# Two blocks on one core: a drain written out by hand, values placed with scores, and a last token tile in two halves

## The diff under test

In the drain, one hand-written order replaces the two passes and the beginning of memory head 0. Six of that head's eight projections (`fill(0)` to `fill(5)`) stand between the last attention steps, one to a step, and the rest of head 0's small products follows; `fill(6)` and `fill(7)` come behind. Memory head 0 gets buffers of its own (`m_v0`, `m_kd0`, `m_c0` and others); the copies of its values and of `o` go from DVE to ACT.

```diff
+            h6, h7 = HD - 2, HD - 1
+            pe.wait_ge(DA["v"], HD)
+            fill(0)
+            scores(h7, 0, 1)
+            turn_probs(h6, NT - 1)
+            times_v(h6, NT - 2, 0)
+            pe.wait_ge(DA["zs"], HD)
+            fill(1)
...
+            fill(3)
+            spread_rows(odg_hi, odg_lo, DA["diag"], HD - 1, DA["spread"])
+            scores(h7, 3, 1)
+            turn_probs(h7, 2)
+            times_v(h7, 1, 1)
+            pe.wait_ge(ML["v"], 1)
+            fill(4)
+            turn_probs(h7, 3)
+            times_v(h7, 2, 1)
...
+            v_turn0(0, rb)
...
+            times_v(h7, 3, 1)
+            pe.wait_ge(ML["v"], 2)
+            fill(5)
+            pe.wait_ge(ML["qk"], 2)
+            for c in range(NT):
+                ch = slice(c * P, (c + 1) * P)
+                ins = pe.matmul(zz[:, 1, ch], m_kT[:, ch], m_qT[:, ch], start=True, stop=True)
+            ins.then_inc(ML["products"], 1)
...
+            pe.wait_ge(ML["ktok"], 1)
+            pe.wait_ge(ML["dmask"], 1)
+            for c, dst in enumerate((zz, tt, oo)):
...
+            pe.wait_ge(ML["state"], 1)
...
+            pe.wait_ge(ML["tanh_o"], 1)
+            fill(6, lambda: spread_rows(odg_hi, odg_lo, DA["diag"], HD, DA["spread"]))
+            pe.wait_ge(ML["tanh_o"], 2)
+            fill(7)
```

```diff
+                    if b < 3 and prev and not prev2:
+                        if b == 0:
+                            dve.wait_ge(G["step"], GATE_STEP["weights"])
+                        gate_rows(*((r_iw, g_iw), (r_mt, g_mt), (r_nm, g_nm))[b])
...
-            gate_rows()
```

```diff
                 if d == 0:
                     pe.wait_ge(MX["vtok"], pr + 1)
                     need(pe, MX["o"], pr)
+                pe.matmul(oo[:, 0, at], s_vmp[:, par, :], s_aTm[:], start=True, stop=False, skip_group_check=True)
                 for k in range(d + 1):
...
-                pe.matmul(oo[:, 0, at], s_vmp[:, par, :], s_aTm[:], start=False, stop=True,
-                          skip_group_check=True).then_inc(MX["pv"], 1)
...
                     if t % 2 == 0:
+                        if t < 4 and prev2:
+                            pair_values(p - 2, NT - 2 + t // 2, par)
+                        if t >= 4 and prev:
+                            pair_values(p - 1, t // 2 - 2, 1 - par)
                         if prev:
                             pair_scores(p - 1, t // 2, 1 - par)
...
-                    else:
-                        if t == 1 and prev2:
-                            pair_values(p - 2, NT - 1, par)
-                        if t > 1 and prev:
-                            pair_values(p - 1, t // 2 - 1, 1 - par)
```

```diff
+                    if last_halves and t == NT - 1:
+                        for nh in range(2):
+                            for j, k in enumerate(ks):
+                                slot, _ = weight_slot(n + j, 0, 0)
+                                ins = half_rows(pairs[t], nh, slot, hi, lo, k, slice(at + t * P, at + (t + 1) * P),
+                                                j == NSLOT - 1)
+                            ins.then_inc(last_halves, 1)
+                        return
...
+            pool.wait_ge(FF["last_sum"], 1)
+            eps(pool.tensor_scalar(n_ms[:, NT - 1:NT], n_ms[:, NT - 1:NT], EPS, None, ALU.add))
+            pool.wait_ge(FF["last_sum"], 2)
+            eps(pool.tensor_tensor(n_ms[:, NT - 1:NT], n_ms[:, NT - 1:NT], n_ms[:, 2 * NT - 1:2 * NT], ALU.add))
+            pool.tensor_tensor(n_rs[:, NT - 1:NT], n_ms[:, NT - 1:NT], half[:, 0:1], ALU.pow).then_inc(N["power1"], 1)
```

More of the change, by code:

```diff
@@ L425, in two_models @@
             "part kept whole added turned square1 sum1 mean1 power1 square2 sum2 mean2 power2 split".split())}
-        FF = sems("ffn", "half u conv gelu y yhi ylo")
+        FF = sems("ffn", "half u conv gelu y yhi ylo last last_sum last_gain")
         out_stored = sem("out_stored")
@@ L524, in _ @@
                 fetch(N_0 + k, 0, 0, w_down_2[0, k * P:(k + 1) * P, :].rearrange("p (m n) -> p m n", n=P))
-            for t in range(NT):
+            for t in range(NT - 1):
                 sp.wait_ge(N["residual"], 3 * NT + t + 1)
                 sp.dma_start(out[0, t * P:(t + 1) * P, :], h[:, t, :]).then_inc(out_stored, 16)
-            sp.wait_ge(out_stored, 16 * NT)
+            for nh in range(2):
+                w = slice(nh * (D // 2), (nh + 1) * (D // 2))
+                sp.wait_ge(N["residual"], 4 * NT + nh)
+                sp.dma_start(out[0, (NT - 1) * P:T, w], h[:, NT - 1, w]).then_inc(out_stored, 16)
+            sp.wait_ge(out_stored, 16 * (NT + 1))
         @block.gpsimd
@@ L733, in softmax, with square_o, round_head, head @@
                                    accum_out=lsum[:, c:c + 1]).then_inc(DA["exp"], 1)
[L735 to L748, removed]
+            def square_o(hd):
+                act.wait_ge(DA["pv"], (hd + 1) * NT)
+                act.activation(osq[:], oo[:, 0, :], ACT.Square).then_inc(DA["square"], 1)
+            def round_head(hd):
+                act.wait_ge(DA["y"], hd + 1)
+                act.activation(y_hi[:, bass.ds(hd, 1), :], ysb[:].unsqueeze(1), ACT.Copy).then_inc(DA["yhi"], 1)
+            def head(hd, par, prev=True, prev2=True):
                 for b in range(4):
@@ L795, in _, with taken, conv_tanh @@
                 head(i * 2 + 3, 1)
-            head(HD, 0, proj=False)
-            head(HD + 1, 1, proj=False, prev=False)
+            def taken(b):
+                finished(M_0 + b)
+                src = pj[:, (M_0 + b) % 2, :]
+                if b < 2:
+                    act.activation(m_cvin0[:, b, KW - 1:KW - 1 + T], src, ACT.Copy).then_inc(ML["conv_in"], 1)
+                elif b < 4:
+                    act.activation(m_vT0[:, b - 2, :], src, ACT.Copy).then_inc(ML["v"], 1)
+                else:
+                    act.activation(m_to0[:, b - 4, :], src, ACT.Tanh, scale=0.5).then_inc(ML["tanh_o"], 1)
+            def conv_tanh(c):
+                act.wait_ge(ML["conv"], c + 1)
+                act.activation(m_tcv[:, c, :], m_cvo[:, c, :], ACT.Tanh, scale=0.5).then_inc(ML["silu_t"], 1)
+            h6, h7 = HD - 2, HD - 1
+            softmax(h6, NT - 1)
+            split(M_0 + 3)
+            softmax(h7, 0)
+            taken(0)
+            split(M_0 + 4)
+            softmax(h7, 1)
+            taken(1)
+            square_o(h6)
+            split(M_0 + 5)
+            softmax(h7, 2)
+            taken(2)
+            split(M_0 + 6)
+            taken(3)
+            round_head(h6)
+            softmax(h7, 3)
+            split(M_0 + 7)
+            taken(4)
+            for v, src in enumerate((rb, aux)):
+                act.wait_ge(ML["vturned"], v + 1)
+                act.activation(m_v0[:, :, v * P:(v + 1) * P], src[:, 0, :].rearrange("p (c n) -> p c n", c=NT),
+                               ACT.Copy).then_inc(ML["vtok"], 1)
+            act.wait_ge(ML["spread"], 1)
+            for c in range(NT):
+                ins = act.activation(m_kd0[:, 1, c, :], zz[:, 0, c * P:(c + 1) * P], ACT.Exp, bias=acol[:, c, 0:1])
+            ins.then_inc(ML["dmask"], 1)
+            square_o(h7)
+            act.activation(o_sb[:], oo[:, 0, :], ACT.Copy).then_inc(DA["o"], 1)
+            conv_tanh(0)
+            conv_tanh(1)
+            split(M_0 + 8)
+            taken(5)
+            act.wait_ge(ML["spread"], 3)
+            act.activation(m_enm0[:], oo[:, 0, :], ACT.Exp, scale=-1.0).then_inc(ML["enm"], 1)
             def ml_tail(hd):
@@ L804, in ml_tail @@
                                    ACT.Copy).then_inc(ML["yhi"], 1)
[L806 to L848, removed]
@@ L1195, in _ @@
                 split(N_0 + k)
-            for t in range(NT):
+            for t in range(NT - 1):
                 sum_row(4, t)
+            for nh in range(2):
+                act.wait_ge(FF["last"], nh + 1)
+                if nh == 0:
+                    act.wait_ge(N["summed"], NT * 3 + NT - 2)
+                act.activation(scaled[4][:, (NT - 1) % 2, nh * 512:(nh + 1) * 512], rows_of[4][NT - 1][:, nh, :], ACT.Square,
+                               scale=D ** -0.5,
+                               accum_out=n_ms[:, NT - 1 + nh * NT:NT + nh * NT]).then_inc(FF["last_sum"], 1)
         @block.tensor
@@ L1273, in rows_product, with half_rows @@
                 return ins
+            def half_rows(dst, nh, slot, hi, lo, k, tok, stop):
+                w = slice(nh * (KD // 2), (nh + 1) * (KD // 2))
+                pe.matmul(dst[:, nh, :], hi[:, k, tok], w_hi[:, slot, w, :], start=False, stop=False)
+                pe.matmul(dst[:, nh, :], lo[:, k, tok], w_hi[:, slot, w, :], start=False, stop=False)
+                return pe.matmul(dst[:, nh, :], hi[:, k, tok], w_lo[:, slot, w, :], start=False, stop=stop)
             def turns(n, pairs, hi, lo, ks, at, start=False, stop=False, done=None, before=None, after=None,
-                      ready=None):
+                      ready=None, last_halves=None):
```

(245 more changed lines are left out.)

230 lines of the change are left out of this document (119 added, 111 removed).

## The computation

```python
# first block, layer 0: differential attention (8 heads) and a chunked linear memory (4 heads)
p = jnp.einsum('bsd,de->bse', h, w_in)
a = softmax(q0 @ k0) - lam * softmax(q1 @ k1);  o = a @ v          # diff_attention, per head
num = qk @ v + inter_w * (q @ C_prev);  den = sum(qk) + inter_w * (q @ n_prev)
h = num / max(abs(den), exp(-m_t))                                 # mlstm_chunkwise, per head
# first block, layer 1: gated spatial mixer
# second block: attention in head pairs beside a convolution branch, then a gated MLP
z = q @ k.T * scale
a = exp(log_beta + survive);  o = a @ v                            # stick_breaking_attention
h = h + rms_norm(mix, g_post_mix)
ffn = (gelu(conv(u)) * g) @ w_down
h = h + rms_norm(ffn, g_post_ffn)
```

## Baseline

| | before |
|---|---|
| median of 3 runs | 1992.64 us (1990.8 to 1994.12) |
| the profiled execution's own time | 1991.04 us |
| its span | 1989.3 us |
| PE busy | 1963.8 us, 99% of the span |
| DVE busy | 1057.6 us, 53% |
| ACT busy | 737.9 us, 37% |
| PE in the chain that ended last | 84%, and 13% of issue |

### One profiled run, no edit

The page is one execution under the profiler, slowest core; times in us unless marked ns, Lnnn a source line. Parts: engine busy times, 40 slices in busy tenths (PEclk is TensorE's granted clock), DMA queues, the critical chain, the costliest instruction groups (busy, mean ns, idle before and its releaser), DMA issues.

```text
span 1989.3 us, 30975 instructions
## 1 busy us (share of the span) xinstructions
PE 1963.8 (99%) x11928; PEld 1691.7 (85%) x11928; DVE 1057.6 (53%) x1618; ACT 737.9 (37%) x1158; POOL 64.8 (3%) x112
## 2 busy tenths in 40 slices
PE   8999998999999999999999999999999999999998
PEld 8777767888888888888899999999999799989886
DVE  5666766666525355552435555555576464444333
ACT  5433332333214233322335545555543243233222
POOL 2000000000002000000100000000000020000000
PEclk9999999999999999999999999999999999999999
DMA  6222211222232233323232222222222333323321
GB/s 174 75 64 74 63 53 53 80 76 71 84 112 96 85 96 88 91 85 117 77 104 75 75 75 75 70 79 65 75 67 83 96 86 94 96 84 95 106 96 53
DMA packets 244001, 167.24 MB, mean 84 GB/s; under 512 B 5293, under 2 KB 231701, under 8 KB 243910
## 3 DMA queue, kind: packets, MB, share of 16 engines
q1 hardware_dynamic: 242224, 160.98, 27.1%
q10 hardware_dynamic: 1286, 4.23, 0.7%
q0 software_dynamic: 400, 0.72, 0.1%
HBM read 163.81 MB, written 2.10 MB: 83 GB/s over the span
## 4 chain that ended last, share of the span: by engine, by line
PE 84%; issue 13%; DVE 1%; ACT 1%; DMA 1%; POOL 0%; SPq 0%; ACTq 0%; POOLq 0%; DVEq 0%
PE pj L1679 9%; PE pj L1681 9%; PE pj L1680 9%; PE pj L1214 6%; PE pj L1213 6%; PE pj L1215 6%; PE zz L1214 2%; PE zz L1213 2%; PE zz L1215 2%; PE zz L1270 2%; PE tr L1270 2%; PE zz L1272 2%; PE tr L1272 2%; PE tr L1271 2%; PE pj L1270 2%
## 5 line engine op out<-in xcount | busy, mean ns | idle before, releaser
L1998 DVE TENSOR_TENSOR w_lo<-raw,w_hi 128x1024 fp32r<-128x1024 f32 x299 | 365.3, 1222 | 297.3 <-ACT w_hi L635 292.6
L635 ACT ACTIVATE w_hi<-raw 128x1024 fp32r<-128x1024 f32 x299 | 314.6, 1053 | 214.4 <-PE tr L1272 140.0
L1679 PE MATMUL pj<-x_hi,w_hi 128*128 128x258 f32 (+1 forms) x1280 | 367.3, 287 | 0.0
L1680 PE MATMUL pj<-x_lo,w_hi 128*128 128x258 f32 (+1 forms) x1280 | 361.5, 282 | 0.0
L1681 PE MATMUL pj<-x_hi,w_lo 128*128 128x258 f32 (+1 forms) x1280 | 361.5, 282 | 0.0
L1213 PE MATMUL pj<-x_hi,w_hi 128*128 128x512 f32 x760 | 307.0, 404 | 0.0
L1214 PE MATMUL pj<-x_lo,w_hi 128*128 128x512 f32 x760 | 302.1, 397 | 0.0
L1215 PE MATMUL pj<-x_hi,w_lo 128*128 128x512 f32 x760 | 299.8, 394 | 0.0
L1680 PEld LDWEIGHTS pj<-x_lo,w_hi 128*128 128x128 f32 x1280 | 241.9, 189 | 0.8
L1679 PEld LDWEIGHTS pj<-x_hi,w_hi 128*128 128x128 f32 x1280 | 241.5, 189 | 1.1
L1681 PEld LDWEIGHTS pj<-x_hi,w_lo 128*128 128x128 f32 x1280 | 241.9, 189 | 0.0
(11 more groups left out here) (578 smaller groups left out, 3502.3 us busy)
## 6 DMA issues: line engine op xcount, KB each, us to landing
raw<-in_l_w_in_dram SPq DMA_DIRECT2D x113, 512.0 KB, 4.0
raw<-in_w_in_dram SPq DMA_DIRECT2D x64, 512.0 KB, 4.0
raw<-in_w_up_gate_dram SPq DMA_DIRECT2D x44, 512.0 KB, 3.8
raw<-in_l_w_out_dram SPq DMA_DIRECT2D x32, 512.0 KB, 3.3
raw<-in_w_down_dram SPq DMA_DIRECT2D x22, 512.0 KB, 3.3
raw<-in_w_proj_conv_dram SPq DMA_DIRECT2D x8, 512.0 KB, 3.7
raw<-in_w_proj_attn_dram SPq DMA_DIRECT2D x8, 512.0 KB, 3.7
raw<-in_w_out_dram SPq DMA_DIRECT2D x8, 512.0 KB, 3.4
```

Source lines behind the costliest of these rows:

```text
L635: act.activation(w_hi[:, slot], raw[:, slot], ACT.Copy).then_inc(hi_done, 1)
L1679: pe.matmul(dst, w_hi[:, slot, k, :], hi[:, k, tok], start=(k == 0), stop=False)
L1680: pe.matmul(dst, w_hi[:, slot, k, :], lo[:, k, tok], start=False, stop=False)
L1998: dve.tensor_tensor(w_lo[:, slot], raw[:, slot], w_hi[:, slot].bitcast(F32), ALU.subtract).then_inc(lo_done, 1)
```

## Forecast, written ahead of the run

PE, busy 99% of the span, was taken to bound the kernel. Drain 11, gate rows 1, values 2.5 and tail 0.7 sum to 15 us, less about 1.5: 1979 us, 8 in 10 between 1973.5 and 1985.5.

## On the chip

The kernel now needs 0.95% less time.

The kernel after takes 1973.27 us (median of 4 runs, 1973.09 to 1974.57), the kernel before 1992.09 us beside it. The ratio is 0.9905, 95% interval 0.9892 to 0.9917: 18.8 us faster. The execution with the profile took 1974.57 us.

What follows compares the result with a forecast made beforehand.

Steps and rivals of the forecast that it cites:

- I leave 3 us of waits there: Drain, stretch between `fill(5)` and `fill(6)`, which has no filler of its own: 3 us of waits left for key scaling and state.
- The drain was forecast at 11 us: From the last attention projection to memory head 1's first product: waits and slow matmuls go, 14.5 - 3, about 11 us net.
- 10 us of waits: Drain: PE's waits, the longest said to be for `m_sel`, `pr` and `pa`, about 10 us in all.
- 4.5 us of slow matmuls: Drain, behind two gaps: some fifteen products at 0.63 us instead of 0.39, and small work between, lose about 4.5 us.
- the longest wait for `pa`: Listed among the drain's longest waits, then placed outside the drain at 2.4 us, with the gate rows perhaps behind it.
- The gate rows, 1 us for spreading them: Outside the drain: the gate rows may be behind the 2.4 us `pa` wait; spreading them counted as 1 us.
- Values with scores, 2.5 us gained: Returns from small matmuls, 0.20 us instead of 0.12: some 26 vanish, with part of the entry; 2 to 4 us, say 2.5.
- the way to the slow side: Values held longer: PE waits half a microsecond in 28 slots, unfilled stretch drops the clock; about 1998 us; slower 0.04.
- for what collides: Whole kernel: about 1.5 us taken off the sum of 15 us for parts of the gain that collide.
- The tail, 0.7 us: Last tile by halves: square and one other operation shorten about 0.5 us each, the extra join gives some back; 0.7 us.

## Looking back

### Why the prediction was wrong

The direction and the main mechanism held, the size did not. 1979 us was forecast, 8 in 10 between 1973.5 and 1985.5; 1973.27 was measured, 0.2 us under the range.

**The main cause of the measured gain** is the drain of the attention pipeline. Its TensorE was idle for 10.1 us of 76.7 and ran at half clock behind two of the gaps; with six projections placed one to a step it is busy for all of 61.1 us at full clock. Three runs show it. With the drain alone the kernel took 1977.29 us beside 1992.35, 15.1 of the 18.8 us. Moving a single one of the six projections behind its step brought back 2.2 us of idle time and half clock, and cost 4.3 us in the drain, 5.5 by the medians. Filling the old gaps with idle transposes kept the clock at 1.00 and shortened the drain by 3.4 us, though transposes and idle time together (11.3 us) took more than the idle time before. Of the 15.6 us, 10.1 are idle time by the records; about 4.8 are the clock, an estimate at half of the 9.6 us that PE worked at a granted clock of 0.50; the other 0.7 were not isolated.

- *"I leave 3 us of waits there", in the stretch between the sixth and the seventh projection.* This is the step that failed. No wait is listed there; about 0.3 us can be read from stretched starts. The scaled keys were ready when the state updates were next in PE's list, and the state 0.19 us before it was wanted, because the small matmuls of that stretch last as long as VectorE's work. The drain was forecast at 11 us (14.5 - 3 is 11.5) and gave 15.6: the reserve is 3 of the 4.6 us between them. The two other terms of the drain were near: 10 us of waits, 10.1 measured, and 4.5 us of slow matmuls, about 4.8. One reading was loose: the longest wait for `pa` lies ahead of the drain, as the forecast itself says one sentence later; inside the drain the third longest wait is the one for the memory's state (`m_nb`), 1.46 us.
- *The gate rows, 1 us for spreading them.* Mis-sized: the drain starts 2.2 us earlier. With the gate rows in one piece PE's wait of 2.4 us for `pa`, the probabilities that it turns, is there, with them in three it is not; the guess at its cause was right, the credit too small.
- *Values with scores, 2.5 us gained.* The merge is worth 3.0 us, but the stage as changed is 1.0 us longer (406.3 us from the first scores to the convolution branch, 405.3 before). It has seven new waits of PE for `cx`, a VectorE product behind projection 5. With the values put back the stretch took 405.4 us; with the values merged and the second half of `cx` one operation earlier it took 402.4, so the waits cost 3.9. The forecast named a new wait as the way to the slow side, on the values' own buffers and with a clock that drops in the unfilled stretch. The drain's clock stayed at 1.00, and the wait came elsewhere, from VectorE's order of work: the scan and the subtraction of the attention weights stand ahead of the second half of `cx`. The only room for it was the 1.5 us set aside "for what collides". So this part was forecast at 1.0 us net gain and lost 1.0; that the total came within 0.2 us of the range is in part luck, as this miss made up for nearly half of the drain's.
- *The tail, 0.7 us.* It gave 1.2 us. Up to the end of the last DVE work it is 3.6 us from the last matmul instead of 4.1, near the forecast; the shorter store, 2.4 us instead of 3.1, was not in the sum.

The Trainium skill, "TensorE: Matmul & The Clock Gate", section "Architectural detail: the array is 16× 32×32, not 1× 128×128", says that the queues of ScalarE and VectorE are strictly first in, first out. By that rule an operation that is ready waits for those written ahead of it, and the trace agrees: the late second half of `cx` began at 1235.52, within 0.1 us of the recorded end of the subtraction ahead of it (1234.61 + 0.99), and putting it one operation earlier took the wait away.

### What to carry to other kernels

A pipeline that drains without its main work is not only idle; the first real work behind a gap may run at half clock too: behind one gap of 2.4 us, the same in both traces, it did in one execution and not in another. Look for work of the next stage that is ready early, give each step of the drain one piece, and lay the chain of every engine beside the rest before setting a reserve for waits. When a group of small matmuls moves, ask which operation of another engine now starts later, and what stands behind that one in its list.

### What the runs showed of the hardware

The clock fell to half without a gap in PE's records. In the profiled execution of the kernel after:

```profile
685.54 1.98 PE L1780 MATMUL oa<-brow,ones 1*128 1x512 f32 x4
687.45 0.50 PE L1271 MATMUL pj<-x_hi,w_hi 128*128 128x512 f32 x1
...
688.52 0.63 PE L1271 MATMUL pj<-x_hi,w_hi 128*128 128x512 f32 x1
```

PE was busy for all of the 8 us from 684 to 692, with a mean granted clock of 0.79 there. What it had just done were four matmuls over a single partition, 1.98 us. At full clock such a product's matmuls start 0.23 us apart, here 0.42 (688.52 to 688.94), which are the levels of 2.4 and 1.2 GHz. The execution of the kernel before shows no such spell at this place: from the first output projection of that layer to the first spatial product it took 194.3 us, this one 195.8. The execution with the drain alone has the spell at the same place, at 691.72. The other spells of the seven traces, gaps and tails aside, stand behind similar groups, of 16 matmuls over 32 partitions (1.94 us, from 1452.95 in the kernel after) or over 8 (1.92 us, from 1592.05 in the kernel before). That these groups are the cause was not tested.

Such spells come and go between executions of one program: the eleven of the kernel with idle transposes had mean clocks of 0.995 to 0.999 and took 1992.46 to 1987.36 us. At about 1.5 us each, they bound what a median of a few runs can tell here. The Trainium skill, "TensorE: Matmul & The Clock Gate", section "Part 1: The HAM clock gate (the "warmup" mystery)", holds that this gate sets one of two levels and that the lower one is the default which activity lifts. The traces agree on the two levels, 0.63 and 0.39 us for the same matmul; which one is the default no run here shows.
